# Hybrid attention and gated DeltaNet layer: the fourth tap of the short convolution moves from TensorE to VectorE

**Trace summary.** How to read it: one execution, slowest core, us unless ns; L and a number is a source line. 1 busy time by engine, 2 the same in 40 slices (tenths; PEclk the granted TensorE clock), 3 DMA queues, 4 the chain that set the end, 5 groups by cost and what they waited for, 6 DMA issues and landing times. The chain is left out here.

```text
span 2558.6 us, 57178 instructions; the slowest of 8 cores (2542.9 to 2558.6 us)
## 1 busy us (share of the span) xinstructions
PE 1843.5 (72%) x20376; PEld 1153.6 (45%) x20376; DVE 856.0 (33%) x1709; ACT 1177.7 (46%) x2359; POOL 722.1 (28%) x1114
## 2 busy tenths in 40 slices
PE   0588888888888888887712567776650079999998
PEld 0244444444444544444511355555540056666665
DVE  1255555555555555545521122222221100000000
ACT  2355666556665556655523355555422232222221
POOL 6243444334443433533301100000000033333333
PEclk9988998888888999998656678887785589999999
DMA  6422222211212111000033111111116710100000
GB/s 198 132 76 59 68 68 68 68 60 59 68 59 68 43 59 59 27 2 2 2 124 115 49 50 51 50 51 51 51 50 246 262 50 34 42 34 34 34 34 26
DMA packets 50402, 171.53 MB, mean 67 GB/s; under 512 B 4560, under 2 KB 4688, under 8 KB 46928
## 3 DMA queue, kind: packets, MB, share of 16 engines
q1 hardware_dynamic: 50128, 167.87, 19.9%
HBM read 151.08 MB, written 16.78 MB: 66 GB/s over the span
## 5 line engine op out<-in xcount | busy, mean ns | idle before, releaser
L552 PE MATMUL ps<-uT,WinD 128*128 128x512 bf16 x1152 | 356.6, 412 | 30.4 <-DVE ckT L842 13.2
L1607 POOL TENSOR_TENSOR aT<-rz 128x256 bf16<-128x256 f32 x256 | 156.0, 612 | 503.9 <-ACT rz L1559 503.1
L1505 PE MATMUL ps<-nT,W 128*128 128x256 bf16 x2048 | 238.4, 281 | 15.6 <-ACT rz L1559 14.4
L725 DVE TENSOR_TENSOR XY<-ps,XY 128x256 bf16<-128x256 f32 x320 | 135.0, 422 | 336.3 <-PE ps L402 335.9
L1559 ACT ACTIVATE rz<-ps 128x256 f32<-128x256 f32 x256 | 97.6, 384 | 312.4 <-PE ps L1505 299.8
L1505 PEld LDWEIGHTS ps<-nT,W 128*128 128x128 bf16 x2048 | 206.0, 101 | 48.4 <-issue 17.6
L598 ACT ACTIVATE ABt<-ps 128x512 bf16<-128x512 f32 (+1 forms) x320 | 177.5, 555 | 107.1 <-PE ps L386 88.8
L1517 PE MATMUL ps<-W,aT 128*128 128x512 bf16 x1024 | 222.3, 379 | 1.5 <-POOL aT L1607 1.5
L687 ACT ACTIVATE prw<-ps 128x512 bf16<-128x512 f32 x144 | 86.7, 602 | 194.3 <-PE ps L552 194.2
L562 PE MATMUL ps<-prw,dgw 128*128 128x512 bf16 x576 | 160.7, 404 | 5.4 <-ACT prw L687 1.9
L1517 PEld LDWEIGHTS ps<-W,aT 128*128 128x128 bf16 x1024 | 99.8, 98 | 120.7 <-issue 1.8
(11 more groups left out here) (267 smaller groups left out, 4386.1 us busy)
## 6 DMA issues: line engine op xcount, KB each, us to landing
xtok<-xs SPq DMA_DIRECT2D x64, 512.0 KB, 3.8
xTq<-xsT SPq DMA_DIRECT2D x64, 512.0 KB, 4.1
fstg<-w_ff SPq DMA_DIRECT2D x32, 1024.0 KB, 6.3
xtA<-xs SPq DMA_DIRECT2D x20, 512.0 KB, 6.1
stgD<-w_in SPq DMA_DIRECT2D x8, 1028.0 KB, 5.8
xres<-xs SPq DMA_DIRECT2D x16, 512.0 KB, 7.6
out<-xres SPq DMA_DIRECT2D x16, 512.0 KB, 2.7
hh<-out SPq DMA_DIRECT2D x16, 512.0 KB, 5.1
```

The costliest lines, as they stand in the source:

```text
L552: m = e.matmul(bank[:, 0:512], lhsT=Wc(kt, c0, c0 + 128), rhs=U[:, kt, :], start=(kt == 0), stop=(kt == 7))
L725: e.tensor_tensor(out=flat(X[:]), in0=ps[4][:, 0:256], in1=flat(X[:]), op=ALU.add).then_inc(s_XY, 1)
L1505: m = e.matmul(ps[z % 4][:, 0:SBT], lhsT=W1[:, kt, ft * 128:(ft + 1) * 128], rhs=nT[ob % 2][:, kt, :], start=(kt == 0), stop=(kt == 7))
L1607: e.tensor_tensor(out=aT[:, ft, :], in0=rz[z % 2][:], in1=rz[z % 2][:], op=ALU.mult).then_inc(s_aT, 1)
```

**Old kernel.**

| | before |
|---|---|
| time, median of 3 runs | 2561.76 us (2559.28 to 2652.28) |
| profiled execution: its time | 2560.16 us |
| profiled execution: span of the slowest core (3) | 2558.6 us |
| spans of the 8 cores | 2542.9 to 2558.6 us |
| granted TensorE clock, by core | 0.852 to 0.860 |
| TensorE busy | 1843.5 us (72%) |
| VectorE busy | 856.0 us (33%) |
| ScalarE busy | 1177.7 us (46%) |
| GpSimd busy | 722.1 us (28%) |

**Task.**

```python
u = rms_norm(h, mix_norm_gain[layer])
proj = u @ w_in[layer]
aq, ak, av, dqkv, dgate, da, db = jnp.split(proj, SPLITS, axis=-1)
...
def causal_short_conv(x, w):
    L = x.shape[1]
    xp = jnp.pad(x, ((0, 0), (CONV_K - 1, 0), (0, 0)))
    y = xp[:, 0:L] * w[0]
    for j in range(1, CONV_K):
        y = y + xp[:, j:j + L] * w[j]
    return jax.nn.silu(y)
```

**Modification.** TensorE does the taps 0 to 2. VectorE adds the fourth, which needs no shift: it reads `prw` without the halo, multiplies by the weight of each channel, adds the PSUM bank and writes f32 to a new buffer `cvb` in SBUF (two of them). Tanh and the SiLU product then read `cvb`, and the bank is free for the next projection once the tap is added. VectorE does the tap at the end of the step in which TensorE convolves, after its other work of that step.

```diff
+            cvb = [SB(s1, f"cvb{i}", [128, 512]) for i in range(2)]
...
                             if ITEMS[q - 2][0] == "h":
                                 e.wait_ge(s_prw, NPW[q - 2])
+                            elif ITEMS[q - 2][0] == "f":
+                                e.wait_ge(s_tp, NCV[q - 2])
...
-                    for j in range(4):
-                        m = e.matmul(ps[q % 2][:, 0:512], lhsT=dgw[:, p, j, :], rhs=prw[:, p, j:j + 512], start=(j == 0), stop=(j == 3))
+                    for j in range(3):
+                        m = e.matmul(ps[q % 2][:, 0:512], lhsT=dgw[:, p, j, :], rhs=prw[:, p, j:j + 512], start=(j == 0), stop=(j == 2))
...
                     if PREV[q] is not None:
                         e.wait_ge(s_hl, NCV[PREV[q]])
+                        e.wait_ge(s_tp, NCV[PREV[q]])
...
                 def silu(q):
+                    if NSI[q] > 2:
+                        e.wait_ge(s_si, NSI[q] - 2)
                     if ITEMS[q][0] == "f":
-                        e.wait_ge(s_pc, NCV[q])
+                        e.wait_ge(s_tp, NCV[q])
+                        e.activation(out=thb[NSI[q] % 2][:], in_=cvb[NCV[q] % 2][:], func=AF.Tanh, scale=0.5).then_inc(s_th, 1)
                     else:
                         e.wait_ge(s_pj, q + 1)
-                    if NSI[q] > 2:
-                        e.wait_ge(s_si, NSI[q] - 2)
-                    e.activation(out=thb[NSI[q] % 2][:], in_=ps[q % 2][:, 0:512], func=AF.Tanh, scale=0.5).then_inc(s_th, 1)
+                        e.activation(out=thb[NSI[q] % 2][:], in_=ps[q % 2][:, 0:512], func=AF.Tanh, scale=0.5).then_inc(s_th, 1)
...
-                    e.scalar_tensor_tensor(out=dst, in0=thb[NSI[q] % 2][:], scalar=1.0, in1=ps[q % 2][:, 0:512], op0=ALU.add, op1=ALU.mult).then_inc(s_si, 1)
+                    y = ps[q % 2][:, 0:512] if kind == "g" else cvb[NCV[q] % 2][:]
+                    e.scalar_tensor_tensor(out=dst, in0=thb[NSI[q] % 2][:], scalar=1.0, in1=y, op0=ALU.add, op1=ALU.mult).then_inc(s_si, 1)
+
+
+                def last_tap(q):
+                    kind, s, p, a0, a1 = ITEMS[q]
+                    f = ftile(p)
+                    e.wait_ge(s_pc, NCV[q])
+                    e.wait_ge(s_prw, NPW[q])
+                    if NCV[q] > 2:
+                        e.wait_ge(s_si, NSI[[x_ for x_ in range(q) if ITEMS[x_][0] == "f"][-2]])
+                    e.scalar_tensor_tensor(out=cvb[NCV[q] % 2][:], in0=prw[:, p, 3:515], scalar=cw[:, 4 * f + 3:4 * f + 4], in1=ps[q % 2][:, 0:512],
+                                           op0=ALU.mult, op1=ALU.add).then_inc(s_tp, 1)
...
                         if a in SILU:
                             silu(SILU[a])
+                        if a in CONV:
+                            last_tap(CONV[a])
```

More of the change, by code:

```diff
@@ L262, in build_program @@
             s_sx, s_xm, s_xr, s_dg, s_prb, s_u = sems(s1, "sx xm xr dg prb u")
-            s_pj, s_prw, s_pc, s_th, s_si, s_sq, s_hl = sems(s1, "pj prw pc th si sq hl")
+            s_pj, s_prw, s_pc, s_tp, s_th, s_si, s_sq, s_hl = sems(s1, "pj prw pc tp th si sq hl")
             s_b7 = sems(s1, "b7")[0]
```

**After the run.** Slower: a run takes 0.87% more time than it did.

The changed kernel took 2583.41 us, median of 5 runs (2577.37 to 2586.35), against 2561.76 us before: a ratio of 1.0087, 95% interval [1.0066, 1.0108], or 22 us slower. The spans of the 8 cores were 2542.9 to 2558.6 us before and 2560.1 to 2583.2 us after. Medians are over all runs of a kernel; in some executions of any of them the cores of one die run some per cent longer at a lower clock, and the ratios leave those out, so differences are taken from the ratios.

What follows compares the result with a forecast made beforehand. The prediction took TensorE, busy about 86% of the first 1,200 us, as the first limit, though not in every step. 23 us saved, 13 us returned and 3 us gained made 13 us less: 2548 us, range 2527 to 2580.

Steps and rivals of the forecast that it cites:

- The ceiling and the part on the path: 144 convolutions: removed matmuls worth 40 us at most; some 60, 17 us, dropped as hidden by TensorE's waits, leaving 23 us.
- The tap on VectorE fits into idle time: 144 added VectorE passes of 0.68 us, about 98 us; in the shown tile the tap fits between two `XY` additions.
- tanh, the SiLU product and `Pm` behind it move by about 0.3 us; this returns part: 0.2 us in 64 tiles, 13 us: Behind the tap: where TensorE waits for `Pm`, the later `Pm` gives back 13 us of the saving.
- The bank released early: Last 16 tiles: the PSUM bank is free sooner, a gain of a few us, entered as 3 us.
- The strongest way to the other side: VectorE's 0.68 us pass delays the `XY` addition TensorE needs; exposed at two thirds of 144 places, 65 us lost, about 2604 us.

**Why the prediction was wrong.**

It forecast 2548 us, 13 us faster, in a range of 2527 to 2580 us; the kernel took 2583.41 us, 22 us slower. The main cause is the tap's place in series: tanh, and all that stands behind tanh and the SiLU product in the fixed orders of ScalarE and VectorE, comes later. With three taps on TensorE and, at the tap's place on VectorE, a pass of the same length and operand memories whose result nobody reads, the kernel took 2539.82 us; with tanh and the product waiting for the pass and reading it, 2583.41 us.

- **The ceiling and the part on the path: right.** The prediction took 40 us for the 144 matmuls and counted 23 us, since TensorE waits for VectorE after most convolutions of step 4. With the fourth tap left out the kernel took 2533.89 us against 2561.36 us before on that chip, 27 us less.
- **The tap on VectorE fits into idle time: right.** An unread pass of the same length cost 1 to 6 us on top of three taps (2539.82 against 2533.89 us), with a higher granted clock in it. The pass took 744 ns and not the 680 ns of the prediction, 107 us in all for 98.
- **The step that failed: "tanh, the SiLU product and `Pm` behind it move by about 0.3 us; this returns part: 0.2 us in 64 tiles, 13 us".** The mechanism was the right one, only its size was off: 13 us were forecast. From the unread pass to the real tap it is 48 us (ratios 0.9900 and 1.0087 of 2561 us), net of the 17 us that the bank's earlier release gives back, so about 65 us. In a plain tile `Pm` came 0.49 us later, not 0.3 us, and the tile took 14.99 us instead of 14.47 us before and 14.32 us with the unread pass. 0.67 us in 48 tiles is 32 us, an estimate from that one tile. Tiles of all eight cores bear it out: those that ran at a clock of 1.0 throughout took 15.69 us after against 14.92 us with the unread pass (means of the third tiles of a block of 512 tokens, 84 and 81 tiles) and 15.19 against 14.72 us (fourth, 61 and 85 tiles). The wait for `Pm` was not confined to the tiles that already had it: in the whole trace of one core it went from 16.9 us in 17 waits to 35.7 us in 43. In the plain tile before, TensorE's matmuls with `Pm` began 0.14 us after `Pm` ended (742.90 against 742.33 + 0.43 us) with no wait recorded: there was no slack to hide 0.49 us in, and the prediction priced this link almost only where TensorE waited already.
- **What the order cost.** With the product moved behind `Pm`, and the tap and every wait kept, the changed kernel took 2553.16 us, 29 us less; the same move in the kernel before changed nothing that can be measured (2564.71 against 2561.36 us, ratio 1.0013 [0.9993, 1.0034]). So some 29 us of the loss are `Pm` held behind a product that waits for tanh that waits for the tap. That is more than the whole loss of 22 us, and twice the 13 us that the prediction gave this link. Of the 65 us, 8 more are the start (next item); close to 30 us are not assigned to one follower. The product's operand, the clock and the other work behind tanh are in them; TensorE's waits for `XY` were 97 us after, 79 us with the unread pass and still 100 us with the product moved (mean of eight cores).
- **Left out: the start.** Until the first tile reaches the inverse, one item paces the next: convolution, tap, tanh, the copy of the next item behind it on ScalarE, convolution. This timeline of the changed kernel has it:

```profile
93.33 0.81 PE L565 MATMUL ps<-prw,dgw 128*128 128x512 bf16 x3 [1.59 <-ACT prw L691]
...
94.32 0.75 DVE L858 SCALAR_TENSOR_TENSOR cvb<-prw,smallt,ps 128x512 f32<-128x512 bf16 x1 [1.86 <-PE ps L565]
95.16 0.63 ACT L698 ACTIVATE thb<-cvb 128x512 f32<-128x512 f32 x1 [1.98 <-DVE cvb L858]
95.70 0.58 ACT L691 ACTIVATE prw<-ps 128x512 bf16<-128x512 f32 x1
...
96.42 0.81 PE L565 MATMUL ps<-prw,dgw 128*128 128x512 bf16 x3 [0.56 <-ACT prw L691]
```

  The engines take turns here. With a sum of squares on ScalarE between tanh and the copy, from the first convolution to the second took 4.13 us (89.20 to 93.33 us) where it took 3.39 us before (89.35 to 92.74 us); without that sum, from the second to the third, nothing was lost (3.09 against 3.16 us). From the first convolution to the twelfth took 52.9 us, 47.1 us before and 46.5 us with the unread pass (mean of eight cores), and the first `XY` addition came at 146.4 us, before at 139.6 us and with the unread pass at 138.6 us. The third tile came 11 us later than before (188.1 against 177.0 us); with the unread pass it came at 174.6 us. Moving the product behind `Pm` left the first addition where it was (145.3 us).
- **Left out: the product's operand moved to SBUF.** The product now reads both tensors from SBUF, and 64 products of the v part took 846 ns on the mean, up to 1.57 us, where they had taken 684 ns; with those of the k part it is 11.7 us more on VectorE (54.1 + 45.1 against 43.8 + 43.7 us). How much of that is on the path was not isolated; it is inside the 48 us. It can be more than it looks: an unread pass with both tensors in SBUF put 26 us more on VectorE than one with a tensor in PSUM, and the kernel took 37 us more (2576.96 against 2539.82 us).
- **The bank released early: right in kind, too small.** The prediction gave it 3 us, in the own tiles alone. With the projection waiting for the product again the changed kernel took 2604.35 us, 17 us more by the ratios, give or take some 12 us. The profiled executions put 9.5 us in the own tiles and 13 us in tiles 3 to 48 (mean of the cores). The trace of before had the price: TensorE's waits for products that held a bank were 25 us, 11 of them ahead of the own tiles (mean of eight cores). Without the early release the change would have lost 39 us.
- **The strongest way to the other side** was put on the passes blocking `XY`, 65 us. Slower was the outcome, but not by that way: TensorE's waits for the `XY` addition right behind the tap rose from 1 to 6 us (tiles 3 to 48, mean of eight cores).
- **The clock.** The granted clock from 140 to 970 us on core 3 was 0.90 before, 0.89 after and 0.96 with the unread pass, which has the same matmuls as the changed kernel. So fewer matmuls did not lower it. Some of the 48 us may have come with the lower clock of the changed kernel, but not all: at a clock of 1.0 the third and fourth tiles of a block still lost 0.6 us to the unread pass on the mean. In 46 tiles that would be 28 of the 44 us between the two runs from tile 3 to 48, an estimate. The clocks differ most in the second tile of a block: 0.79 and 20.4 us after, 0.99 and 18.1 us with the unread pass. That the longer waits of TensorE brought the low level (1.2 GHz) more often fits the runs and was not tried by itself.

**What to carry to other kernels.**

Work moved to an engine with idle time is priced not by the passes but by who waits for their result: list the instructions that follow the new link in the fixed order of each engine, and ask how much slack each has, also where no wait is seen yet. If one of them feeds the bottleneck and does not need the new result, put it ahead; here that one move turned 22 us lost into 7 us won. To measure what a pass costs by itself, run it unread in the same place with operands in the same memories; an unread pass with other operands gave the wrong verdict here.

**What the runs showed of the hardware that was not expected.**

In a run in which VectorE did an unread pass of the tap's size from SBUF alone, that pass had a median of 752 ns and took up to 1,624 ns beside GpSimd's passes, while the tap, with one tensor in PSUM, had a median of 747 ns and never took over 750 ns in the eight cores. One such pass of 1.33 us began at 560.37 us while a pass of GpSimd ran from 560.12 to 561.15 us; beside another, of 0.75 us from 569.82 us, it was GpSimd that was held, 1.47 us for a pass that takes 1.04 us. The Trainium skill, SBUF — State Buffer, Who interferes with whom, says that VectorE and GpSimd share one port pair by an exclusive lock; its section on the two sides says that a VectorE instruction with two SBUF inputs contends for it with a GpSimd instruction that reads SBUF. The runs agree: on core 3 the longest pass is 0.88 us over the shortest (1,623 - 741 ns), a little less than one of GpSimd's passes of 1.04 us.

Tanh over 128x512 f32 took 595 ns from PSUM before and 630 ns from SBUF after. The Trainium skill, Perfetto Trace Analysis, Optimizing Scalar/DVE Operations, gives an access overhead of about 93 ns for ScalarE on SBUF and 51 ns on PSUM, as engine-busy time, and says that the latency in a profile is about twice that. The measured difference of 35 ns is near the 42 ns between the two figures, and not near twice that.

The tap took 744 ns where the product, of the same shape and also with one operand in PSUM, took 684 ns. They differ in the types of the operands and in the scalar, which the tap reads per partition; which of these the 60 ns are was not tried.
